# A first weight row in the convolution's buffer, half a ring place prefetched, small loads moved ahead, the last stores halved

## The edit

The first double (expert column 0, part 0) is now fetched as two rows of 1 MB. Row 0 goes to `cvm`, the convolution's buffer, once the mixer has left it; row 1 goes to its half of the ring place. The other half takes row 0 of `doubles[10]` ahead of time, and after the first release only row 1 of `doubles[10]` is fetched. Apart from that, ScalarE's queue issues the two `wsc` loads ahead of the four `prm` loads and no longer behind the first norm; TensorE runs 20 filler products at the start where it ran 12; and the last scaling and the stores go by halves of a tile.

```diff
+        FIRST, AHEAD = doubles[0], doubles[DOUBLES]
+        ahead = cvm[:, :, :].rearrange("p a s -> p (a s)")
...
         def here(eng, d):
+            if d == FIRST:
+                eng.wait_ge(sem("first_full"), 32)
+                return
...
+            def fetch_row(d, row, dst, e, signal):
+                sp.dma_start(by_block(dst, 1), rows_of(GU, e, d[2])[:, :, row * PIECE:(row + 1) * PIECE]).then_inc(sem(signal), 16)
+
+            def fetch_ahead():
+                fetch_row(FIRST, 1, double(FIRST)[:, PIECE:2 * PIECE], fixed(FIRST[1]), "first_full")
+                fetch_row(AHEAD, 0, double(AHEAD)[:, 0:PIECE], fixed(AHEAD[1]), full(place_at[AHEAD])[0])
...
-                    fetch(i, fixed(doubles[i][1]))
+                    fetch_ahead() if i == 0 else fetch(i, fixed(doubles[i][1]))
...
                 fetch(i, fixed(doubles[i][1]))
+                if s == 7:
+                    sp.wait_ge(sem("piece_done"), UP_FIRST + 2)
+                    fetch_row(FIRST, 0, ahead, fixed(FIRST[1]), "first_full")
...
                 if not whole(i):
                     sp.wait_ge(sem("double_done"), i - DOUBLES + 1)
-                    fetch(i, expert[col])
+                    if doubles[i] == AHEAD:
+                        fetch_row(AHEAD, 1, double(AHEAD)[:, PIECE:2 * PIECE], expert[col], full(place_at[AHEAD])[0])
+                    else:
+                        fetch(i, expert[col])
...
             for t in range(T):
-                sp.wait_ge(sem("result_ready"), t + 1)
-                sp.dma_start(out.rearrange("b (t p) d -> p (b t) d", p=P)[:, t, :], hn[:, t, :]).then_inc(sem("stored"), 16)
-            sp.wait_ge(sem("stored"), 16 * T)
+                for n in range(2):
+                    half = slice(n * HALF, (n + 1) * HALF)
+                    sp.wait_ge(sem("result_ready"), 2 * t + n + 1)
+                    sp.dma_start(out.rearrange("b (t p) d -> p (b t) d", p=P)[:, t, half], hn[:, t, half]).then_inc(sem("stored"), 16)
+            sp.wait_ge(sem("stored"), 16 * 2 * T)
...
-            keep_busy(12)
+            keep_busy(20)
...
-                        mm = gate_up_row(k, xT_lone[:, k, :] if n == N_GROUPS else xT[:, k, e * SLOTS:(e + 1) * SLOTS], double(d))
+                        w = ahead if d == FIRST and k == 0 else double(d)
+                        mm = gate_up_row(k, xT_lone[:, k, :] if n == N_GROUPS else xT[:, k, e * SLOTS:(e + 1) * SLOTS], w)
...
-                dve.scalar_tensor_tensor(out=hn[:, t, :].rearrange("p (n c) -> p n c", n=2), in0=sums[t][:, :, :],
-                                         scalar=rstd[:, t:t + 1], in1=fnorm[:, :].rearrange("p (n c) -> p n c", n=2),
-                                         op0=ALU.mult, op1=ALU.mult).then_inc(sem("result_ready"), 1)
+                for n in range(2):
+                    half = slice(n * HALF, (n + 1) * HALF)
+                    dve.scalar_tensor_tensor(out=hn[:, t, half], in0=sums[t][:, n, :], scalar=rstd[:, t:t + 1],
+                                             in1=fnorm[:, half], op0=ALU.mult, op1=ALU.mult).then_inc(sem("result_ready"), 1)
...
             se.activation(rstd[:, :], rstd[:, :], ACT.Sqrt).then_inc(sem("root_warm"), 1)
 
+            se.dma_start(wsc[:, :, 0:2 * H], w_in_v[:, :, c_ga:c_ga + 2 * H]).then_inc(sem("scal_loaded"), 16)
+            se.dma_start(wsc[:, :, 2 * H:4 * H], w_in_v[:, :, c_mi:c_mi + 2 * H]).then_inc(sem("scal_loaded"), 16)
...
             se.activation(hn[:, 1, HALF:D], xs[:, 1, HALF:D], ACT.Identity, scale=rstd[:, 1:2]).then_inc(sem("hn_ready"), 1)
-            se.dma_start(wsc[:, :, 0:2 * H], w_in_v[:, :, c_ga:c_ga + 2 * H]).then_inc(sem("scal_loaded"), 16)
-            se.dma_start(wsc[:, :, 2 * H:4 * H], w_in_v[:, :, c_mi:c_mi + 2 * H]).then_inc(sem("scal_loaded"), 16)
```

## The program it belongs to

```
def moe_ffn(h, w_router, b_router, w_gate_up, b_gate_up, w_down, b_down):
    logits = hf @ w_router + b_router
    top_val, top_idx = lax.top_k(logits, TOP_K)      # 4 of 32
    gates = jax.nn.softmax(top_val, axis=-1)
    ...
    def expert_block(args):
        gu = xb @ w_gate_up[e] + b_gate_up[e]        # 1024 x 2048 weights
        gate = jnp.minimum(gu[..., ::2], SWIGLU_LIMIT)
        up = jnp.clip(gu[..., 1::2], -SWIGLU_LIMIT, SWIGLU_LIMIT)
        act = gate * jax.nn.sigmoid(SWIGLU_ALPHA * gate) * (up + 1.0)
        return act @ w_down[e] + b_down[e]           # 1024 x 1024 weights

h = rms_norm(x, norm_mix[l]);  x = x + token_mixer(h, ...)
h = rms_norm(x, norm_ffn[l]);  x = x + moe_ffn(h, ...)
return rms_norm(x, norm_final)
```

## Baseline

| what | value |
|---|---|
| median of three runs | 1205.96 us |
| profiled execution, its own time | 1205.66 us |
| its span | 1203.9 us |
| PE busy | 1143.1 us (95%) |
| DVE, ACT busy | 309.5 us, 128.9 us |
| chain that ended last | PE 67%, DMA 30%, DVE 2% |
| HBM read | 441.66 MB |
| DMA rate in the slices of the expert stage but the last | 412 to 437 GB/s |

### Its profile

The page is one execution under the profiler, slowest core; times in us unless marked ns, Lnnn a source line. Parts: engine busy times, 40 slices in busy tenths (PEclk is TensorE's granted clock), DMA queues, the critical chain, the costliest instruction groups (busy, mean ns, idle before and its releaser), DMA issues.

```text
span 1203.9 us, 13240 instructions
## 1 busy us (share of the span) xinstructions
PE 1143.1 (95%) x5647; PEld 576.1 (48%) x5647; DVE 309.5 (26%) x735; ACT 128.9 (11%) x218; POOL 14.1 (1%) x39
## 2 busy tenths in 40 slices
PE   6999999999999999999989899999999898989897
PEld 5888888965434344343424243434434242425232
DVE  2588742435402021111202020212202020202021
ACT  2651110001000000000000000000000000000012
POOL 1000100000000000000000000000000000000000
PEclk8999999999999999999999999999999999999999
DMA  9744744568999999999999999999999999999994
GB/s 284 216 144 135 265 149 140 186 269 312 428 433 424 434 432 426 430 429 434 424 436 422 436 424 435 427 428 435 423 434 425 433 427 437 422 434 428 434 418 200
DMA packets 55243, 443.99 MB, mean 369 GB/s; under 512 B 7492, under 2 KB 32304, under 8 KB 36624
## 3 DMA queue, kind: packets, MB, share of 16 engines
q1 hardware_dynamic: 49904, 438.32, 88.1%
q10 hardware_dynamic: 4448, 2.43, 1.0%
q0 software_dynamic: 832, 2.37, 0.6%
HBM read 441.66 MB, written 1.45 MB: 368 GB/s over the span
## 4 chain that ended last, share of the span: by engine, by line
PE 67%; DMA 30%; DVE 2%; issue 0%; SPq 0%; ACT 0%; ACTq 0%; DVEq 0%
PE bank L936 27%; DMA ring<-in_w_gate_up 23%; PE bank L590 14%; PE bank L1000 7%; DMA ring<-in_w_down 6%; PE bank L1039 4%; PE bank L904 4%; PE bank L851 2%; PE bank L819 1%; PE bank L808 1%; DMA vb<-in_w_in 1%; PE bank L928 1%; DVE cvg L1654 1%; PE bank L1024 1%; PE bank L606 1%; PE bank L613 1%
## 5 line engine op out<-in xcount | busy, mean ns | idle before, releaser
L936 PE MATMUL bank<-ring,cvg 128*64 128x512 f32 x2048 | 459.3, 605 | 26.2 <-DMA ring<-in_w_gate_up 25.9
L936 PEld LDWEIGHTS bank<-ring,cvg 128*64 128x64 f32 x2048 | 146.9, 139 | 318.9 <-issue 277.7
L1000 PE MATMUL bank<-ring,cvg 128*64 128x512 f32 x1024 | 226.0, 596 | 12.9 <-DMA ring<-in_w_down 12.9
L1664 DVE TENSOR_SCALAR cvm<-bank 128x512 f32<-128x512 f32 x33 | 22.8, 692 | 642.9 <-PE bank L936 642.9
L590 PE MATMUL bank<-ring 128*128 128x256 f32 x768 | 171.5, 382 | 0.4 <-DVE ring L1250 0.4
L590 PEld LDWEIGHTS bank<-ring 128*128 128x128 f32 x768 | 145.1, 191 | 21.3 <-issue 1.6
L1000 PEld LDWEIGHTS bank<-ring,cvg 128*64 128x64 f32 x1024 | 75.4, 138 | 160.2 <-issue 160.2
L2068 ACT ACTIVATE cvm<-cvm 128x512 f32<-128x512 f32 x33 | 20.8, 630 | 526.7 <-DVE cvm L1664 526.7
L904 PEld LDWEIGHTS bank<-ltm,hn 128*128 128x128 f32 x480 | 55.9, 192 | 7.5 <-issue 7.5
L1039 PE MATMUL bank<-vb,ltm 128*128 128x512 f32 x128 | 58.0, 594 | 0.0
L904 PE MATMUL bank<-ltm,hn 128*128 128x128 f32 x480 | 56.4, 275 | 0.0
(11 more groups left out here) (354 smaller groups left out, 547.9 us busy)
## 6 DMA issues: line engine op xcount, KB each, us to landing
ring<-in_w_gate_up SPq DMA_DIRECT2D x55, 4096.0 KB, 34.5
ring<-in_w_down SPq DMA_DIRECT2D x58, 2048.0 KB, 36.3
ring<-in_w_gate_up SPq DMA_DIRECT2D x18, 2048.0 KB, 12.9
ring<-in_w_in SPq DMA_DIRECT2D x24, 1024.0 KB, 5.8
ring<-in_w_down SPq DMA_DIRECT2D x12, 1024.0 KB, 35.9
ring<-in_w_out SPq DMA_DIRECT2D x4, 1024.0 KB, 5.0
ring<-in_w_up_ml SPq DMA_DIRECT2D x2, 1024.0 KB, 5.0
ring<-in_w_up_gdn SPq DMA_DIRECT2D x2, 1024.0 KB, 5.1
```

Source lines behind the costliest of these rows:

```text
L936: mm = pe.matmul(B[4 + half][side * SLOTS:(side + 1) * SLOTS, :], rows, w[:, (k % 2) * PIECE + at:(k % 2) * PIECE + at + HALF], start=Fals ...
L1000: mm = pe.matmul(B[6 + half][e * SLOTS:(e + 1) * SLOTS, :], actT[:, e, at:at + SLOTS], by_block(double(of[e]), 4)[:, j, half * HALF:(half ...
L1664: dve.tensor_scalar(g2, both[:, :, :, 0], SWIGLU_LIMIT, None, ALU.min).then_inc(sem("glu_g_ready"), 1)
```

## A guess before measuring

It took the weight stream through the DMA engines to bound the kernel in the expert stage. 1205.96 + 0.6 - 0.5 - 0.2, shaded down by the open gain at the start, gave 1205.2 us, range 1201.2 to 1207.8.

## Timing with the edit

The changed kernel took 1199.75 us (median of 5 runs, 1198.97 to 1201.11); the kernel before, beside it, 1206.04 us (5 runs, 1205.16 to 1207.18). The profiled execution took 1198.97 us, its span 1197.2 us for 1203.9.

What follows compares the result with a forecast made beforehand.

Steps and rivals of the forecast that it cites:

- the prediction's term for the start: Start of the kernel: parameters queue behind the scalar weights, scalar products at about 22.8 instead of 22.17 us, 0.6 us later.
- a gain of up to 4 us: Start of the kernel: 32-byte pieces might go faster in the emptier first microseconds, winning up to 4 us through to the end.
- a fall of the clock: At the start: `prm` near 18 us, first products at lower clock after idling, 1209 us; over 0.2% slower had chance 0.14.
- the early megabyte: Expert stage: halving the eleventh double leaves the DMA idle until the second release; 0 to 0.3 us won, not 2.4.
- the stores: End of the kernel: the last store carries half as much behind the last scaling, counted as 0.5 us less.
- Without slack behind this point: Start of the kernel: TensorE works on without slack behind the scalar products, so up to 4 us won there reaches the end.

## Afterwards

### Why the prediction was wrong

The main cause of the 6.3 us is the start, and in it the scalar weights' earlier loads. With the start alone changed the kernel took 1201.10 us for 1205.52, 4.4 us less; with the start put back and all else of the change kept it took 1204.38 us, 1.1 us less. With only the filler at the start put back from 20 products to 12 it took 1200.69 us, 4.8 us less, so the longer filler is not the main part. In the traces the first expert begins at 282.85 us instead of 288.25, 5.4 us earlier where the prediction's term for the start was 0.6 us later.

- **The start was sized wrong, and with the wrong sign.** The prediction took the 13.3 us that the scalar weights needed from issue to landing as their own time, set them at 15 us when issued 7 us earlier, queued the parameters behind them at 15.3 us, and came to 0.6 us later. The parameters were there at 11.45 us and TensorE at its scalar products at 18.91 instead of 22.17 us, 3.3 us earlier. The prediction named a gain of up to 4 us, should the small pieces go faster early in the kernel, but left it out of its term. The 13.3 us were the price of company: with the following 1 MB pieces of the input projection held back until the scalar weights had landed, the same loads took 4.8 us and the kernel 1200.66 us for 1205.33. Early in the changed kernel those pieces aren't issued yet (the third goes out at 8.40 us), and the loads took 9.1 us. The Trainium skill, page "DMA: Bandwidth & Descriptors", section "Issuing engines are not separate DMA queues", says that transfers started by different engines end up on the same 16 DMA engines and interleave there. The trace agrees: the loads are ScalarE's, the pieces SyncE's, and 4.8 became 13.3 us.
- **The clock was counted on one side only.** The prediction named a fall of the clock as a loss that a late parameter would bring, and didn't see that the kernel before was paying for one. While TensorE idled 7 us the granted clock fell to 0.50 (1.2 GHz) and stayed there for the next 5 us of products; without the idle time it stayed at 1.00, and 2.5 us fell away. Filling the wait of the kernel before with idle products kept the clock at 1.00 and took the same 2.5 us out of that stretch, so the clock is the cause. Without these 2.5 us the time would have stayed in the stated range: 1205.96 less the 3.3 us and 0.5 us each for the early megabyte and the stores is 1201.7 us, by an estimate, and the range began at 1201.2. The Trainium skill, page "TensorE: Matmul & The Clock Gate", section "What's actually happening", says that the throttled state is the default and activity releases it. The trace agrees, with 0.50 in the stretch of no products.
- **The early megabyte: the mechanism was there, its price too low.** The prediction let the eleventh double just fill the 5.1 us between two releases, so that halving it wins 0 to 0.3 us and not the 2.4 us of a megabyte. The 4.9 us for its fetch were the rate of a stream alone; in that stretch the down biases share the DMA engines (a third of their time; what this cost the double no run shows), and it landed 9.9 us after its issue. Halved, it let the twelfth double land 2.1 us sooner after its issue. The idle time that the prediction expected came too: in the 3 us behind the second release the engines moved 0.61 MB for 1.31, by an estimate 1.6 us of the stream at 430 GB/s. At the end of the expert stage 0.5 us of gain are seen in the mean of the traces and 0.8 us in the pair of before and after. With the start put back the whole gain was 1.1 us with an interval of 0 to 2.2 us, stores included, so the full 2.4 us beside the stores are ruled out.
- **The stores held.** The prediction counted 0.5 us for the last store by halves. From the last down products to the end it is 13.54 us for 14.02, and some 0.45 us less in each of the three traces that have the halves.
- **"Without slack behind this point" held only up to some 5 to 7 us.** Of 5.74 us won at the 42 products behind the scalar ones 5.40 reached the experts. With the pieces held back 9.83 us were won there and 5.10 reached them. The convolution on ScalarE and VectorE then held TensorE for 2.19 us: ScalarE was issuing transfers until 20.54 us, 2.6 us after its input was there, and then had four table loads of 1.28 us. That left 6.77 us, and behind this wait the granted clock was 0.68 for 5.4 us, which cost another 1.7 us. With the wait of the kernel before filled with idle products, the weights came 1.0 us later and the same convolution took another 1.04 us: 0.3 us of the 2.5 were left at the experts, and the kernel took 1204.62 us for 1205.52.

### What to carry to other kernels

A time from issue to landing belongs to the traffic that ran beside the transfer as well as to its bytes, as the 4.8 and 13.3 us of the same loads show: before it is carried to another place in the program, ask which large transfers share the DMA engines here and there, and if in doubt hold those back once. An idle wait of TensorE can be charged twice, once for its length and once for the slow products behind it; the granted clock and the time of one product behind the wait show it. And a wait that is taken away wins at most the distance to the next engine that is late, here ScalarE with the convolution, some 5 to 7 us behind; and if TensorE then idles for that one, the clock may fall again, as it did here behind a wait of 2.19 us.

### What the runs showed of the hardware

Two loads of 32 KB in pieces of 32 bytes took at most 4.8 us with the later 1 MB transfers of another queue held back, and up to 13.3 us, or 14.5 us in the kernel with the wait filled, beside them. The 20 filler products at the start, 40 instructions in the trace, took 7.48 us in one trace and 6.44 us in another, with the same instructions. Behind the first TensorE waited 2.44 us, the granted clock stayed at 1.00, and eight transposes took 1.04 us; behind the second it waited 3.63 us, the clock was 0.59 in the stretch behind, and they took 1.69 us. So a filler of fixed length doesn't hold the clock in every run.
